# Strassen block products for the gate and up matrices of two feed-forwards, and 268-token pieces, in a one-core hybrid encoder step

## The chip, the cores and the metric

The kernel runs on one core of a Trainium2 chip. What counts is the device time of one execution in microseconds (us), as the median of the runs.

## The reference, cut to what matters

One layer of a streaming encoder works on 1072 tokens: 16 meta tokens, 1024 prompt frames and 32 frames of a running stream, each with 1024 features.

```python
def ffn_step(h, g, b, wg, wu, wd):          # wg, wu: 1024 x 2816, wd: 2816 x 1024
    return layer_norm(ALPHA * h + 0.5 * ((silu(h @ wg) * (h @ wu)) @ wd), g, b)

h = ffn_step(h, ln1_g, ln1_b, ffn1_wg, ffn1_wu, ffn1_wd)
# a sparse attention and a recurrence on h give oa and ob (512 features each)
mixed = (sigmoid(ga) * (oa @ w_a_proj) + sigmoid(gb) * (ob @ w_b_proj)) @ w_out
h = layer_norm(ALPHA * h + mixed, ln2_g, ln2_b)
h = ffn_step(h, ln3_g, ln3_b, ffn2_wg, ffn2_wu, ffn2_wd)
```

Everything is float32. The kernel makes each float32 product out of three products of rounded parts: with x = hi + lo and w = hi + lo it sums hi·hi, hi·lo and lo·hi (`product3`, L67 to L71; all its matmuls carry these three lines in the profile). The hi parts are copies to the type fp32r, the lo parts are what the copy left.

## The kernel before, in words

Activations lie with features on the 128 partitions and tokens along the free axis: `y` is 128 x 8 x 1072. `CHUNKS` (L34) cuts the tokens into 384, 384 and 304. The program has three stages, each with its instructions written out per engine and ordered by semaphores: `front` (L518: load, first feed-forward, first norm) with `index_and_project`, which goes on in the same block; `mixers`, untouched by the change; and `back` (L2215: the mixers' output, second norm, second feed-forward, last norm).

**A feed-forward** (`Ffn`, L316) goes through the 2816 hidden features in 11 groups of 256. Groups 1 to 9 are a loop on each engine (`pe_middle` L464, `act_middle`, `pool_groups`, `dve_middle`); groups 0 and 10 are written out, interleaved with what stands before and after.

- TensorE: for each of two hidden tiles and three chunks, 24 matmuls for gate (`ffn_psg`) and 24 for up (`ffn_psu`) (`up_half`, L424), then for each chunk 8 results of the down product with 6 matmuls each (`down`, L446; `ffn_psd`, two banks). That is 288 and 144 matmuls.
- ScalarE: hi parts of the weights (L377, L383) and silu (L390).
- VectorE: gate times up (L480), the hidden's hi and lo part (L485, L487), and the sum of each down result into `y` (`sums`, L494; L505).
- GpSimd: lo parts of the weights (L405, L409), in pieces of 128 x 2048.
- SyncE: one load of 1 MB each of gate, up and down weights per group (`loads`, L357).

**The mixers' output** in `back` goes through pairs of feature tiles, four pairs: per pair, `up(i, x)` for six combinations of chunk and tile (24 matmuls each), `mix` on VectorE (L2477: five instructions), and `down(i, n)` for three chunks (48 matmuls each, L2408), summed into `y` by L2509 and L2512. The tiles of `w_out` come through one raw tile: load, `split_down` on ScalarE (L2306; from the second pair on it waits for the pair's last down product), `rest_down` on GpSimd (L2367), and only then the next load. The first of them also waits until all lo parts of the operands are made (L2521).

**A norm** (`Norm`, L204) takes a chunk through mean (8 matmuls), `centre` (VectorE, two instructions), `squares` (ScalarE, four), variance (8 matmuls), `deviation` (ScalarE), `scale` (VectorE, a reciprocal and two products), `heads` (ScalarE, eight scalings and two hi parts) and `rests` (VectorE, two lo parts). The last norm (`LastNorm`) turns `y` back to rows, tile of 128 tokens by tile (nine): two `bn_stats` (L748), factors, normalise on ScalarE, gamma on GpSimd, beta on VectorE (L766), store.

In the last group of either feed-forward the products go chunk by chunk, so that the sums of chunk 0 are done while chunks 1 and 2 are still multiplied.

## Time and profile before

| what | value |
|---|---|
| three runs | 2806.72, 2808.49, 2813.4 us |
| median | 2808.49 us |
| span of the profiled execution, first to last instruction | 2812.3 us |
| the span less the median | 3.8 us |
| TensorE busy | 2667.0 us, 95% of the span |

The span is that of one execution, and nothing that the profile shows lies around it; it is inside the range of the three runs. Times in the rows are microseconds from the first instruction unless a column says ns. A row of the timeline has start, duration, engine, line, operation, out<-in, shape and count. Matmuls overlap: the duration of one is not its cost, the distance between two starts is.

### The profile page before, as it was taken

The page shows a single profiled execution, that of the slowest core. Times are in us where ns is not written, and L with a number is a line of the kernel's source. Part 1 is how long each engine was busy: PE and PEld are TensorE (multiplying, and loading weights), DVE is VectorE, ACT ScalarE, POOL GpSimd, SP SyncE. Part 2 cuts the span into 40 slices and gives each one's busy share as a digit, 9 for nine tenths or more (in the row PEclk, how much of TensorE's full clock was granted, in tenths as well). Part 3 has the DMA queues.
Part 4 walks back from the last instruction along what each step waited for, and adds up shares of the span by engine and source line. Part 5 has one row for each costly group of instructions (what it writes and reads, how often), then busy time and mean ns, then how long its engine had stood idle before and what let it go on. Part 6 is the DMA issues. An engine that isn't in the chain of part 4 may idle for free. (4 is left out here: it accounts for less than half of the span.)

```text
span 2812.3 us, 41153 instructions
## 1 busy us (share of the span) xinstructions
PE 2667.0 (95%) x16196; PEld 2582.1 (92%) x16196; DVE 1343.4 (48%) x2866; ACT 682.8 (24%) x1096; POOL 518.7 (18%) x196
## 2 busy tenths in 40 slices
PE   8999999999989999999989986999999999999996
PEld 7999999999978889999988876987899999999995
DVE  3333333333335679999536574556533333333336
ACT  4111111111025553222535563002411111111103
POOL 0211111111101111222211221111111111111113
PEclk9999999999999999999989898999999999999997
DMA  4111111111012112222220004320111111111101
GB/s 153 46 45 45 45 45 45 45 45 45 17 38 71 27 31 54 93 93 93 69 94 2 9 1 129 116 80 23 45 46 45 45 45 45 45 45 45 45 15 62
DMA packets 148045, 149.15 MB, mean 53 GB/s; under 512 B 20529, under 2 KB 134801, under 8 KB 147937
## 3 DMA queue, kind: packets, MB, share of 16 engines
q1 hardware_dynamic: 144480, 134.48, 15.6%
q10 hardware_dynamic: 3456, 13.17, 1.2%
q8 instruction: 74, 1.21, 0.2%
q14 instruction: 35, 0.28, 0.0%
HBM read 123.82 MB, written 23.79 MB: 52 GB/s over the span
## 5 line engine op out<-in xcount | busy, mean ns | idle before, releaser
L480 DVE TENSOR_TENSOR ffn_prod<-ffn_gate,ffn_psu 128x384 f32<-128x384 f32 x132 | 69.5, 526 | 800.7 <-ACT ffn_gate L390 795.1
L390 ACT ACTIVATE ffn_gate<-ffn_psg 128x384 f32<-128x384 f32 x132 | 61.8, 468 | 1260.9 <-PE ffn_psu L71 1260.8
L69 PE MATMUL ffn_psd<-ffn_hid_hi,ffn_dn_hi 128*128 128x384 f32 (+1 forms) x1056 | 354.5, 336 | 12.7 <-DVE y L505 10.9
L505 DVE TENSOR_TENSOR y<-y,ffn_psd 128x384 f32<-128x384 f32 (+1 forms) x480 | 250.9, 526 | 218.5 <-PE ffn_psd L71 218.5
L69 PE MATMUL ffn_psg<-h_hi,ffn_up_hi 128*128 128x384 f32 (+1 forms) x1056 | 346.5, 328 | 7.9 <-DVE ffn_up_lo L405 6.2
L69 PE MATMUL ixp_ps<-h_hi,ixp_hi 128*128 128x384 f32 (+1 forms) x1032 | 340.2, 330 | 13.9 <-DVE h_lo L293 3.9
L71 PE MATMUL ffn_psd<-ffn_hid_hi,ffn_dn_lo 128*128 128x384 f32 (+1 forms) x1056 | 344.5, 326 | 0.0
L70 PE MATMUL ffn_psd<-ffn_hid_lo,ffn_dn_hi 128*128 128x384 f32 (+1 forms) x1056 | 344.2, 326 | 0.0
L70 PE MATMUL ffn_psg<-h_lo,ffn_up_hi 128*128 128x384 f32 (+1 forms) x1056 | 344.2, 326 | 0.0
L69 PE MATMUL ffn_psu<-h_hi,ffn_up_hi 128*128 128x384 f32 (+1 forms) x1056 | 344.0, 326 | 0.0
L71 PE MATMUL ffn_psg<-h_hi,ffn_up_lo 128*128 128x384 f32 (+1 forms) x1056 | 343.2, 325 | 0.0
L71 PE MATMUL ffn_psu<-h_hi,ffn_up_lo 128*128 128x384 f32 (+1 forms) x1056 | 343.0, 325 | 0.0
L70 PE MATMUL ffn_psu<-h_lo,ffn_up_hi 128*128 128x384 f32 (+1 forms) x1056 | 342.1, 324 | 0.0
L70 PE MATMUL ixp_ps<-h_lo,ixp_hi 128*128 128x384 f32 (+1 forms) x1032 | 337.7, 327 | 0.0
L71 PE MATMUL ixp_ps<-h_hi,ixp_lo 128*128 128x384 f32 (+1 forms) x1032 | 336.9, 326 | 0.0
L409 POOL TENSOR_TENSOR ffn_dn_lo<-ffn_dn_raw,ffn_dn_hi 128x2048 fp32r<-128x2048 f32 x22 | 101.7, 4624 | 912.6 <-ACT ffn_dn_hi L383 912.6
L405 POOL TENSOR_TENSOR ffn_up_lo<-ffn_up_raw,ffn_up_hi 128x2048 fp32r<-128x2048 f32 x42 | 194.3, 4627 | 333.6 <-ACT ffn_up_hi L377 333.6
L69 PEld LDWEIGHTS ffn_psd<-ffn_hid_hi,ffn_dn_hi 128*128 128x128 f32 x1056 | 198.9, 188 | 28.4 <-DVE y L505 18.1
L863 POOL TENSOR_TENSOR ixp_lo<-ixp_raw,ixp_hi 128x1024 fp32r<-128x1024 f32 x43 | 111.8, 2601 | 548.7 <-ACT ixp_hi L858 548.7
L69 PEld LDWEIGHTS ixp_ps<-h_hi,ixp_hi 128*128 128x128 f32 x1032 | 195.7, 190 | 15.5 <-issue 6.7
L69 PEld LDWEIGHTS ffn_psg<-h_hi,ffn_up_hi 128*128 128x128 f32 x1056 | 199.2, 189 | 8.8 <-DVE ffn_up_lo L405 6.4
L70 PEld LDWEIGHTS ffn_psd<-ffn_hid_lo,ffn_dn_hi 128*128 128x128 f32 x1056 | 199.6, 189 | 0.3
(327 smaller groups left out, 4935.2 us busy)
## 6 DMA issues: line engine op xcount, KB each, us to landing
ffn_dn_raw<-in_ffn_wd SPq DMA_DIRECT2D x22, 1024.0 KB, 4.9
ffn_up_raw<-in_ffn_wg SPq DMA_DIRECT2D x20, 1024.0 KB, 5.5
ffn_up_raw<-in_ffn_wu SPq DMA_DIRECT2D x20, 1024.0 KB, 7.9
ixp_raw<-in_w_in SPq DMA_DIRECT2D x39, 512.0 KB, 3.8
spill<-y ACTq DMA_DIRECT2D x24, 536.0 KB, 2.7
mo_sig<-spill SPq DMA_DIRECT2D x32, 192.0 KB, 3.8
mo_dn_raw<-in_w_out SPq DMA_DIRECT2D x8, 512.0 KB, 3.5
y_spill<-y SPq DMA_DIRECT2D x2, 1536.0 KB, 7.0
```

The source lines that it names most:

```text
L69: pe.matmul(out, w_hi, x_hi, start=first, stop=False)
L70: pe.matmul(out, w_hi, x_lo, start=False, stop=False)
L71: return pe.matmul(out, w_lo, x_hi, start=False, stop=last)
L390: act.activation(self.gate[:, k % 2, 0:w], self.ps_gate[k % banks][:, 0:w], ACT.Silu).then_inc(self.silu_done, 1)
L405: eng.tensor_tensor(self.up_lo[:, j], self.up_view(j), self.up_hi[:, j].bitcast(F32), ALU.subtract).then_inc(self.up_lo_done, 1)
L409: pool.tensor_tensor(self.dn_lo[:], self.dn_raw[:], self.dn_hi[:].bitcast(F32), ALU.subtract).then_inc(self.dn_lo_done, 1)
L480: dve.tensor_tensor(self.prod[:, k % 2, 0:w], self.gate[:, k % 2, 0:w], self.ps_up[k % banks][:, 0:w], ALU.mult).then_inc(self.prod_done, 1)
L505: dve.tensor_tensor(y, y, self.ps_dn[o % 2][:, 0:w], ALU.add).then_inc(self.y_done, 1)
L863: pool.tensor_tensor(self.lo[b], self.raw[:, n % 2], self.hi[b].bitcast(F32), ALU.subtract).then_inc(self.lo_done, 1)
```

## The change

The gate product and the up product of a group become Strassen's seven block products, in Winograd's form: the weight block (1024 features x 256 hidden) and the activations are each cut into 2 x 2 blocks, by half of the features and hidden tile, and by half of the features and token piece. Pieces are 268 tokens (`PIECES`, four), taken in two pairs (s = 0, 1). An operand of a product is a block or a sum of blocks; the seven activation operands are made once, in group 0, and stay; the seven weight operands are made for each matrix in each group. Each product has 12 matmuls (four feature tiles, three parts) of 268 columns. Results are collected in two PSUM banks per pair of pieces, copied out and added to by ScalarE and VectorE.

```diff
+PW = 268
+PIECES = [(PW * p, PW) for p in range(T // PW)]
+NP = len(PIECES)
...
+    STEADY = [(o, s) for o in range(7) for s in range(2)]
+    START = [(0, 0), (1, 0), (2, 0), (3, 0), (4, 0), (5, 0), (0, 1), (1, 1), (2, 1), (3, 1), (6, 0), (4, 1), (5, 1), (6, 1)]
+    SLOTS, OPERANDS, RESULTS = 6, 18, 60
...
+    DOWN = [(2 * q + o, 2 * s + t) for q in range(4) for t in range(2) for o in range(2) for s in range(2)]
+    DOWN_LAST = [(o, p) for p in range(NP) for o in range(KD)]
...
+    def loads(self, sp):
+        def rest(i):
+            sp.wait_ge(self.wlo_done, i * self.OPERANDS + 7)
+            self.load_up(sp, i, 1)
+            sp.wait_ge(self.wlo_done, i * self.OPERANDS + 14)
+            self.load_down(sp, i)
...
+    def add(self, dve, i, u, k):
+        a11, a12, a21, a22 = (self.raw[:, h:h + 4, j * P:(j + 1) * P] for h, j in ((0, 0), (4, 0), (0, 1), (4, 1)))
...
+    def x_sums(self, dve, s, ks=range(4)):
...
+            out, a, b = ((t3, b22, b12), (t1, b12, b11), (t2, b22, t1), (t4, b21, t2))[k]
+            dve.tensor_tensor(out, a, b, ALU.subtract).then_inc(self.xsum_done, 1)
...
+    def product(self, pe, i, u, o, s):
+        first = isinstance(i, int) and i == 0
+        if s == 0 or (first and u == 0):
+            pe.wait_ge(self.wlo_done, i * self.OPERANDS + (7 * u + o + 1))
+        if first and u == 0:
+            pe.wait_ge(self.xlo_done[o], s + 1)
+        if o == 0 and u == 0 and not first:
+            pe.wait_ge(self.y_done, i * 32 - (2 if s == 0 else 0))
+        done = i * 4 + (2 * u + s + 1)
+        if o >= 2:
+            pe.wait_ge({2: self.d0, 3: self.c11, 4: self.u2, 5: self.d2, 6: self.c22}[o], done)
+        out = self.bank(u, "D" if o in (0, 2, 5) else "A", s)
+        hi, lo = self.operand(self.w_hi, 7 * u + o), self.operand(self.w_lo, 7 * u + o)
+        x_hi, x_lo = self.cols(self.x_hi, o, s), self.cols(self.x_lo, o, s)
+        for k in range(4):
+            pe.matmul(out, hi[:, k, :], x_hi[:, k, :], start=k == 0 and o in (0, 1, 2), stop=False, skip_group_check=True)
+            pe.matmul(out, hi[:, k, :], x_lo[:, k, :], start=False, stop=False, skip_group_check=True)
+            mm = pe.matmul(out, lo[:, k, :], x_hi[:, k, :], start=False, stop=k == 3, skip_group_check=True)
+        mm.then_inc(self.mm, 1)
...
+    def down(self, pe, i, x, order):
+        o, p = order[x]
...
+        pe.wait_ge(self.hid_done, i * 8 + {0: 5, 1: 7, 2: 6, 3: 8}[p])
+        pe.wait_ge(self.wlo_done, i * self.OPERANDS + (15 + q))
+        if x >= 4:
+            pe.wait_ge(self.y_done, i * 32 + (x - 3))
...
+    def pe_group(self, pe, i):
+        self.pe_up(pe, i, 0)
+        self.pe_up(pe, i, 1)
+        for x in range(32):
+            self.down(pe, i, x, self.DOWN)
...
+    def dve_up(self, dve, i):
+        for b, part in (("11", self.c11_sum), ("22", self.c22_sum), ("21", self.c21_sum), ("12", None)):
+            for s in range(2):
+                if part:
+                    part(dve, i, 1, s)
+                self.prod(dve, i, b, s)
+            for s in range(2):
+                self.hid_rest(dve, i, b, s)
```

Per group the other engines have: ScalarE 18 hi parts of 128 x 512 (`split`), 12 copies out of PSUM (`d0_copy`, `d2_copy`, `u2_copy`), 8 silu and 8 hi parts of the hidden (`hid_head`), all of 268 columns; VectorE 12 sums of results (`c11_sum`, `c22_sum`, `c21_sum`), 8 products, 8 lo parts (`hid_rest`), 32 sums into `y`, of 268 columns each, and 8 weight sums of 128 x 512 (`add`); GpSimd 18 lo parts of 128 x 512 (`rest`). The down results use four PSUM banks. Gate, up and down weights go one after the other through one raw tile of 1 MB.

In group 0 the activation operands are made between the products: for each s four sums (`x_sums`), seven hi parts (`x_head`) and seven lo parts (`x_rest`), all of 4 x 268 columns. The lo parts are divided between VectorE and GpSimd. From `front`:

```diff
+        f.x_sums(dve, 0)
+        f.x_rest(dve, 0, 2)
+        f.c11_sum(dve, 0, 0, 0)
+        f.x_rest(dve, 0, 3)
+        f.x_rest(dve, 0, 4)
...
+    def pool_start(self, pool):
+        self.x_rest(pool, 0, 5)
+        self.x_rest(pool, 0, 6)
+        self.rest(pool, 0, 6)
+        for o in range(4, 7):
+            self.x_rest(pool, 1, o)
```

The norms and the mixers' output work on the four pieces. Per pair TensorE has eight `up` and four `down`:

```diff
-            for x in range(3):
-                up(i, x)
-            down(i, 0)
-            up(i, 3)
...
+        for i in range(PAIRS - 1):
+            up(i, 0)
+            for n in range(NP):
+                up(i, 2 * n + 1)
+                if n + 1 < NP:
+                    up(i, 2 * n + 2)
+                down(i, n)
...
+        for n in range(NP):
+            if n + 1 < NP:
+                up(i, 2 * n + 3)
+            pe.wait_ge(y_done, DOWNS * i + KD * (n + 1))
+            norm.mean(pe, n)
+            if n + 2 < NP:
+                up(i, 2 * n + 4)
+            if n + 1 < NP:
+                down(i, n + 1)
+                norm.variance(pe, n)
+        for x, (o, s) in enumerate(f.START):
+            f.product(pe, 0, 0, o, s)
+            if x == 3:
+                norm.variance(pe, NP - 1)
```

On VectorE the last pair has, in this order, `mix` 0 to 2, sums of piece 0, `mix` 3, centre 0, `mix` 4, sums 1, two weight sums, `mix` 5, scale 0, centre 1, `mix` 6, sums 2, two weight sums, `mix` 7, scale 1, centre 2, sums 3; on ScalarE the third weight split of group 0 stands ahead of the squares of piece 1. The last group of a feed-forward makes all its products first and then the down results piece by piece (`DOWN_LAST`); means, variances and turns stand between them. In the last norm VectorE takes tiles 0 to 3 among these sums and tiles 4 to 8 behind them.

## Rows read from the trace of the kernel before

**Rows 1.** The page's head and its TensorE line of part 1.

```profile
span 2812.3 us, 41153 instructions
...
PE 2667.0 (95%) x16196; PEld 2582.1 (92%) x16196; DVE 1343.4 (48%) x2866; ACT 682.8 (24%) x1096; POOL 518.7 (18%) x196
```

**Rows 2.** Stages: length, busy time of each engine, granted clock, DMA share, GB/s.

```profile
17.63:97.03 79.40, 77.89 (x481) 76.89 (x482) 29.29 (x48) 21.67 (x23) 13.83 (x3) 0.98 0.30 98
...
1730.50:1899.50 169.00, 146.59 (x864) 143.99 (x865) 98.55 (x166) 18.75 (x17) 30.07 (x16) 0.95 0.43 131
1899.50:1972.10 72.60, 65.96 (x338) 58.28 (x337) 43.50 (x63) 20.19 (x22) 15.18 (x5) 0.95 0.07 23
1972.10:2060.10 88.00, 85.98 (x482) 80.68 (x481) 44.89 (x54) 32.05 (x40) 14.63 (x4) 0.98 0.19 60
2060.10:2701.40 641.30, 638.99 (x3890) 632.34 (x3889) 204.99 (x378) 73.95 (x81) 124.41 (x27) 1.00 0.13 43
2701.40:2812.30 110.90, 83.38 (x506) 80.42 (x504) 52.81 (x97) 24.55 (x30) 25.77 (x10) 0.87 0.11 40
```

**Rows 3.** Timeline of TensorE: first matmuls of a group, its down part, the next group.

```profile
310.73 0.34 PE L69 MATMUL ffn_psg<-h_hi,ffn_up_hi 128*128 128x384 f32 x1
...
357.57 0.34 PE L69 MATMUL ffn_psd<-ffn_hid_hi,ffn_dn_hi 128*128 128x384 f32 x1
...
381.97 0.34 PE L69 MATMUL ffn_psg<-h_hi,ffn_up_hi 128*128 128x384 f32 x1
```

**Rows 4.** Timeline of TensorE: twelve matmuls of 304 columns; 264 columns, three steps.

```profile
1795.95 0.30 PE L69 MATMUL mo_psd<-mo_mix_hi,mo_dn_hi 128*128 128x304 f32 x1
...
1797.46 0.30 PE L71 MATMUL mo_psd<-mo_mix_hi,mo_dn_lo 128*128 128x304 f32 x1
...
1543.52 0.29 PE L813 MATMUL mx_s<-ka_lo,mx_stack 128*128 128x264 f32 x1
...
1543.88 0.27 PE L1943 MATMUL mx_t<-ident,mx_prob 128*128 128x128 f32 x1
```

**Rows 5.** Groups by line and shape, VectorE and ScalarE: busy us, mean ns, idle before.

```profile
L505 DVE TENSOR_TENSOR y<-y,ffn_psd 128x384 f32<-128x384 f32 x320 | 175.6, 554 | 153.4 <-PE ffn_psd L71 153.4
L505 DVE TENSOR_TENSOR y<-y,ffn_psd 128x304 f32<-128x304 f32 x160 | 75.2, 471 | 65.1 <-PE ffn_psd L71 65.1
...
L2489 DVE TENSOR_TENSOR mo_pa<-mo_pa,mo_pb 128x384 f32<-128x384 f32 x16 | 13.3, 831 | 0.5
...
L200 DVE TENSOR_TENSOR h_lo<-y,h_hi 128x1024 fp32r<-128x1024 f32 x8 | 9.8, 1225 | 17.5 <-ACT y L195 17.5
...
L858 ACT ACTIVATE ixp_hi<-ixp_raw 128x1024 fp32r<-128x1024 f32 x43 | 45.3, 1058 | 11.1 <-ACT y L882 11.0
...
L1004 ACT ACTIVATE rc_grow<-y 128x268 f32<-128x268 f32 x32 | 12.3, 426 | 14.1 <-DVE rq L1051 11.6 <-DVE rc_kk L1051 2.5
```

**Rows 6.** Timeline of ScalarE and GpSimd: the two w_out tiles after the first pair.

```profile
1797.86 1.06 ACT L2306 ACTIVATE mo_dn_hi<-mo_dn_raw 128x1024 fp32r<-128x1024 f32 x1 [1.17 <-PE mo_psd L71]
...
1806.65 2.40 POOL L2367 TENSOR_TENSOR mo_dn_lo<-mo_dn_raw,mo_dn_hi 128x1024 fp32r<-128x1024 f32 x1 [4.92 <-ACT mo_dn_hi L2306]
```

**Rows 7.** TensorE's waits: us in total, times, longest.

```profile
PE mo_psd L69 <- POOL mo_dn_lo L2367: 12.2, 1, 12.2
PE ffn_psd L69 <- DVE y L505: 10.9, 22, 4.7
...
PE mo_psd L69 <- DVE mo_mix_lo L2497: 7.5, 4, 2.4
```

**Rows 8.** Chain of waits at the end: the last sum, then two tiles of the last norm.

```profile
2779.43 0.47 DVE y L505
...
2790.17 1.22 DVE ln_st L748 x2
...
2793.85 1.22 DVE ln_st L748 x2
```

More of the change, by code:

```diff
@@ L385, in silu @@
-    def silu(self, act, i, k, n, banks=3, first=False):
-        act.wait_ge(self.up_mm, i * 6 + (k + 1))
-        if not (first and k < 2):
-            act.wait_ge(self.prod_done, i * 6 + (k - 1))
-        w = CHUNKS[n][1]
-        act.activation(self.gate[:, k % 2, 0:w], self.ps_gate[k % banks][:, 0:w], ACT.Silu).then_inc(self.silu_done, 1)
+        self.raw, self.raw_dn = at(c.RAW, "raw", [P, KD, 2 * P]), at(c.RAW, "raw_dn", [P, 2, D])
+        self.w_hi = [at(c.RING + 4096 * r, f"wh{r}", [P, 512], F32R) for r in range(self.SLOTS)]
@@ new lines, in c21_sum, with silu @@
+    def c21_sum(self, dve, i, u, s):
+        dve.wait_ge(self.mm, self.at(i, u, 5, s))
+        dve.wait_ge(self.u2, i * 4 + (2 * u + s + 1))
+        out = self.block((self.gate, self.up)[u], "21", s)
+        dve.tensor_tensor(out, out, self.bank(u, "D", s), ALU.add).then_inc(self.c21, 1)
+    def silu(self, act, i, b, s):
+        out = self.block(self.gate, b, s)
+        if b == "12":
+            act.wait_ge(self.mm, self.at(i, 0, 6, s))
+            src = self.bank(0, "A", s)
+        else:
+            act.wait_ge({"11": self.c11, "22": self.c22, "21": self.c21}[b], i * 4 + (s + 1))
+            src = out
+        act.activation(out, src, ACT.Silu).then_inc(self.silu_done, 1)
@@ new lines, in prod, with hid_head @@
+    def prod(self, dve, i, b, s):
+        dve.wait_ge(self.silu_done, i * 8 + 8)
+        out, gate = self.block(self.up, b, s), self.block(self.gate, b, s)
+        if b == "12":
+            dve.wait_ge(self.mm, self.at(i, 1, 6, s))
+            src = self.bank(1, "A", s)
+        else:
+            dve.wait_ge({"11": self.c11, "22": self.c22, "21": self.c21}[b], i * 4 + (s + 3))
+            src = out
+        dve.tensor_tensor(out, gate, src, ALU.mult).then_inc(self.prod_done, 1)
+    def hid_head(self, act, i, b, s):
+        act.wait_ge(self.prod_done, i * 8 + (self.HIDDEN.index((b, s)) + 1))
+        act.activation(self.block(self.hid_hi, b, s), self.block(self.up, b, s), ACT.Copy).then_inc(self.hhi_done, 1)
@@ L539, in _ @@
         ld.identity(pool)
-        f.pool_groups(pool)
+        for idx in range(6):
+            f.rest(pool, 0, idx)
+        pool.wait_ge(ld.turned, 9)
+        f.pool_start(pool)
+        f.pool_middle(pool)
         norm.constants(pool)
@@ L646, in front @@
+        f.dve_middle(dve)
+        f.dve_gate(dve, L)
+        f.dve_up(dve, L)
+        for x in range(32):
+            f.sums(dve, L, x, f.DOWN_LAST)
+            if x in (17, 25):
+                norm.scale(dve, x // 8 - 2)
+            if x in (9, 17, 25):
+                norm.centre(dve, x // 8 - 1)
     return f, norm
 class LastNorm:
-    PAIR = [2, 2, 2, 0, 1, 2, 0, 1, 2]
-    BEFORE = {1: 0, 2: 1, 5: 2, 6: 3, 7: 4, 8: 5}
+    PAIR = [4, 6, 4, 6, 4, 6, 0, 2, 4]
+    BEFORE = {2: 0, 3: 1, 4: 2, 5: 3, 8: 4}
@@ L655 @@
+    PIECE = [0, 0, 1, 1, 2, 2, 3, 3, 3]
     NT = len(TT)
@@ L1493, in _ @@
         norm.rests(dve, 0)
-        norm.scale(dve, 1)
-        norm.centre(dve, 2)
         norm.rests(dve, 1)
         norm.scale(dve, 2)
+        norm.centre(dve, 3)
         norm.rests(dve, 2)
+        norm.scale(dve, 3)
+        norm.rests(dve, 3)
         for n in range(4):
@@ L2544, in _ @@
+        i = PAIRS - 1
+        mix(i, 0)
+        mix(i, 1)
+        mix(i, 2)
+        sums(i, 0)
+        mix(i, 3)
+        norm.centre(dve, 0)
+        mix(i, 4)
+        sums(i, 1)
+        f.add(dve, 0, 0, 0)
+        f.add(dve, 0, 0, 1)
+        mix(i, 5)
+        norm.scale(dve, 0)
+        norm.centre(dve, 1)
+        mix(i, 6)
+        sums(i, 2)
+        f.add(dve, 0, 0, 2)
+        f.add(dve, 0, 0, 3)
+        mix(i, 7)
         norm.scale(dve, 1)
         norm.centre(dve, 2)
-        f.hidden(dve, 0, 0, 0, 0, first=True)
@@ L2571, in _ @@
+        f.dve_up(dve, L)
+        for x in range(32):
+            f.sums(dve, L, x, f.DOWN_LAST)
+            if x >= 15 and x % 4 == 3 and x < 31:
+                ln.dve_step(dve, x // 4 - 3)
+        for s in range(4, ln.NT + 2):
             ln.dve_step(dve, s)
```

1013 lines of the change are left out of this document (551 added, 462 removed).

## The prediction

> **What bounds the kernel now.** I read the page's head first: TensorE is busy for 2667.0 of 2812.3 us, VectorE for half, ScalarE and GpSimd for a quarter or less [rows 1]. The windows by stage come next: the nine middle groups of a feed-forward take 641.30 us with 638.99 busy at granted clock 1.00, so TensorE alone sets 18 of the 22 groups; the mixers' output is idle for 22 us, the last pair with the norm for 6.6, the end for 27.5 [rows 2]. The timeline of one group shows how TensorE's time is made: 46.84 us for 288 matmuls of the up part, 24.40 for 144 of the down part, 71.24 in all [rows 3]. A matmul of the up part takes 162.6 ns at a mean of 357.3 columns, 0.455 ns a column. So the question is how many columns are left, whether the pace per column holds at 268, and what the new work on the other engines delays where TensorE has no long stretch to hide it. The end and the w_out chain are read from [rows 6, 8].
>
> The profiled execution is 3.8 us above the median of the runs; I sum against its span and take 3.8 off. The runs spread over 0.24%, so 0.3% is about what a measurement of this kernel can tell from no change.
>
> **Middle groups.** Gate and up become 2 x 7 products x 2 pairs of pieces x 12 = 336 matmuls, down 32 x 6 = 192: 528 of 268 columns for 432 before. In columns that is 141,504 for 154,368. No matmul of 268 columns stands in the trace. Twelve of 304 columns start 137 ns apart (0.451 a column), and three steps at 264 columns took 120 each [rows 4]. In proportion 268 gives 121 to 122; I take 122, nearest to the 264 row. The bounds are 120 and 137, the latter if the pace stops falling at 304. 528 x 0.122 = 64.4 us. Before, 144 down matmuls at the up part's pace would be 23.4, so 1.0 us goes at the hand-over from up to down; the waits for L505 (10.9 us in 22, one of 4.7 elsewhere [rows 7]) are about 0.3 per group of it. Four banks remove most of these; I keep 0.8. Group: 65.2, saving 6.05, times 18 = **-109**.
>
> What hides the rest in a group: VectorE has 60 instructions at 0.43 us (554 and 471 ns at 384 and 304 columns, 36 columns less) and 8 weight sums of 512 elements at about 0.7 (half of 1225 is 0.61; by the 831 at 384 it would be 1.1), 31.5 us; ScalarE 28 at 0.43 and 18 at 0.63, 23 us; GpSimd 18 halves of a 2.40 us instruction, 22 us [rows 5, 6]. All lie under 65. Without that cover each would cost its own length. Loads stay at three of 1 MB; at the 131 GB/s of the mixers' stage one lasts 8 us [rows 2], and by the order of rests and loads they land about 13, 33 and 47 us into the group, needed at 20.5, 41 and 65. The tightest wait is that for a result copied out between products: 0.43 and a semaphore within one product's 12 x 0.122 = 1.46 us.
>
> **First feed-forward's start.** Group 0 was 79.40 us, 77.89 busy [rows 2]. Now the 14 activation operands are made between its products. ScalarE has 14 heads at 1.1 us (1058 ns at 1024 elements [rows 5]), six copied tiles at about 1.05, 7 splits, 14 small ones: 32 us. VectorE has 17 sums and rests at 1.28 (1225 at 1024), four weight sums, six result sums: 27. GpSimd has five rests at 2.5 and seven of 1.2: 21. TensorE has only 20.5 of gate products beside this. I place the gate's end at ScalarE's 32, plus 5 for the first copy, sum, head and rest in a row, 4 for the last rest and product, 3 for waits between: 44. Then up 20.5, down 23.4, 0.8: 88.7, **+9**. Bounds: -6 (all hidden, the group as short as the others) and +20 (three engines half one after the other).
>
> **Group 10 and first norm.** -6 from the products; the norm now stands beside down results only, not beside up products, and a scale and a centre in front of sums hold banks: +1.5. **-4.5**.
>
> **Mixers' output, first three pairs.** Columns are as before, so is the pace per column. At the start TensorE waited 12.2 us for w_out's lo part [rows 7], behind three ups of 384 columns (72 x 0.174 = 12.5 us). Three ups now last 72 x 0.122 = 8.8: 3.7 more is bare, and the lo part waits for a fourth operand piece, 0.9: +4.6. At each pair's end the chain split, rest, load, split, rest took 11.2 us from the pair's last down to the second tile's lo part [rows 6]. It lay under 12.5 us of ups; under 8.8 it shows by 2.4, or by 4.8 if the load, in line on SyncE's queue behind the next pair's signals, comes 2.4 later. I take the middle, 3.6, at two boundaries: +7.2. Behind the waiting down stand the next ups, so nothing else fills it. The waits for the mixes (7.5 in 4 [rows 7]) shrink with shorter pieces, about -1.5 a pair, -4.5. Sum **+7**, bounds -5 and +20.
>
> **Last pair, second norm, group 0 of the second feed-forward.** Before 72.60 + 88.00 [rows 2]. The third boundary adds 3.6. On VectorE scale and centre (about 7 us: a reciprocal and four instructions of four tiles) stand ahead of the sums of pieces 1 and 2, and two banks let TensorE go only two results ahead: stalls of 5.6 and 5.8, less the 6.6 that idled here before, less 3 that ups cover: +1.8 to a round 78. The first gate load stands behind w_out's last lo part on SyncE, where it stood early before; that lo part is ready ahead of this pair's first down, so the round itself covers the 8 us of the load and the splits behind it. Squares of a piece are queued on ScalarE behind weight splits that wait for VectorE's weight sums. Then the operands are made as in the first start, the last piece's norm at the head of them: 88.00 to 97.7. **+15**, bounds -8 and +30.
>
> **End.** Group 10 -6. Last sum to end is 32.4 us (2779.43 to 2812.3), with six tiles of the last norm behind it at 3.68 each (2790.17 to 2793.85 [rows 8]); five are left now: -3.7. **-9.5** with small waits.
>
> Sum: -109 + 9 - 4.5 + 7 + 15 - 9.5 = -92; span 2720, median **2716**, 3.3% faster.
>
> **Pages against rows.** The rows give 162.6 ns at 357.3 columns and 137 at 304 [rows 3, 4]. The Trainium skill, TensorE: Matmul & The Clock Gate, section Back-to-back issue gap, gives a warm gap of columns over 2.4 GHz plus 2.5 ns; that is 151 and 129 ns, and the trace does not agree. By it 268 columns would be 114 ns. The same page, section LDWEIGHTS (loading the stationary operand), has a weight load of 128 columns last 128/1.2, about 107 ns as an estimate; no row here has shorter matmuls at full pace that would show it as a floor.
>
> **Rivals.**
>
> *Starts cost nothing* (0.10): the two first groups and the norms keep TensorE fed, so the lower bounds hold: -6, -5 and -8 instead of +9, +7 and +15 are 50 us off the forecast, 2666. For it: VectorE and ScalarE sums are under 35 us. Against: each product in these groups needs operands from three engines in a row.
>
> *Hand-overs in each group* (0.16): three engines' results stand between products now: gate to up, up to down, group to group. One such hand-over cost 1.0 us before [rows 3]; three more of them in 18 groups are 54 us, 2770. For it: copies out must fit in 1.46 us and VectorE has the sums into `y`, the sums of results and the weight sums in one queue. L2489, with both inputs in SBUF, took 831 ns against 554 with one in PSUM [rows 5]; eight weight sums and eight hidden rests per group are of that kind, beside 18 GpSimd instructions of 1.2 us. If each of the 16 waited for one of them, VectorE had 20 us more, 51 of 65. Against: that is still under TensorE. The Trainium skill, SBUF — State Buffer, section SBUF: two separate sides, says that a VectorE instruction with two SBUF inputs and a GpSimd instruction that reads SBUF lock each other out of a shared pair of ports for whole instructions; the 831 agrees, though these rows don't show a lock.
>
> *Pace in proportion to 2.4 GHz* (0.02): at 114 ns, 528 x 8 ns x 18 = 76 us less: 2640. Rows speak against it. It is the issue-gap rule above.
>
> *Slower: the pace stops falling* (0.06). Every matmul also loads its 128 weight columns; PEld is busy for 92% of the span [rows 1], and if load and issue, not columns, set the step below 304 columns, it stays at 137. Then a group is 528 x 0.137 + 0.8 = 73.1, 1.9 longer than before: 18 groups +34, and with the starts and the ends' -6 terms gone about +70: near 2880. It decides from (71.24 - 0.8)/528 = 133 ns. Against it: 120 at 264 columns, though only three steps. Of the 0.06, 0.04 lies slower, 0.02 near no change (133 to 134).
>
> The forecast keeps 0.66.
>
> **Range.** 2675 to 2775: the forecast's own bounds are a pace of 120 (-19) to 125 (+29) and the starts' and mixers' bounds, which don't all fall together; the top takes in the hand-over case at 2770, the bottom most of the way to 2666. Left out: the pace that stops, the 2.4 GHz pace and half of the costless starts. Chances: faster 0.94, same 0.02, slower 0.04.
>
> **What would show it.** In the timeline of TensorE: 268-column steps of 122 ns, groups of 65.2 us; at 125 a group is 1.6 longer. In the windows: first group about 88, nine middle groups about 587, last pair 78, next group 98. In the waits: the wait for w_out's lo parts rises from 12.2 to 17 and comes back at each pair with 2.4 to 4.8; waits for copies and result sums (the copies of the first block, the sums into c11 and c22) stay under 0.3 us each if the forecast holds, 1 us each if the hand-over case does. At the end, the last sum stands 29 us before the end. Wrong would be a 304-like step, a middle group that waits for weights' lo parts (ring of six slots, loads through one raw tile), or a first group under 80.

## The result, and the profile after

| what | before | after |
|---|---|---|
| median of four runs each | 2807.95 us | 2779.35 us (2776.34 to 2786.36) |
| ratio | 1 | 0.9907, 95% interval 0.9886 to 0.9928 |
| span of the profiled execution | 2812.3 us | 2784.7 us |
| TensorE busy | 2667.0 us, 95% | 2568.4 us, 92% |

The change makes the kernel 28.6 us faster, where 92 were forecast (2716 us, range 2675 to 2775): right in sign, outside the range, under a third of the gain. The head of the page of after:

```profile
span 2784.7 us, 51434 instructions
...
PE 2568.4 (92%) x18756; PEld 2497.5 (90%) x18756; DVE 1633.1 (59%) x3541; ACT 978.3 (35%) x1954; POOL 786.2 (28%) x538
```

TensorE is busy for 98.6 us less, and most of that has come back as waiting. Where the time goes is seen in the windows of after by stage (length; busy time of PE, PEld, DVE, ACT, POOL; granted clock, DMA share, GB/s), against [rows 2]:

```profile
16.75:118.02 101.27, 81.45 (x576) 79.39 (x577) 62.81 (x85) 40.37 (x73) 44.69 (x26) 0.87 0.10 32
118.02:713.17 595.15, 587.87 (x4754) 585.95 (x4753) 301.32 (x612) 192.12 (x414) 216.57 (x162) 1.00 0.14 48
713.17:817.71 104.54, 95.92 (x642) 89.72 (x641) 59.15 (x83) 44.99 (x81) 29.18 (x19) 0.95 0.22 64
817.71:1702.77 885.06, 823.37 (x5222) 779.46 (x5220) 615.11 (x1626) 377.55 (x760) 154.70 (x93) 0.96 0.16 50
1702.77:1885.95 183.18, 149.19 (x1152) 147.26 (x1153) 104.55 (x222) 19.72 (x19) 28.81 (x16) 0.94 0.37 111
1885.95:1984.11 98.16, 82.20 (x498) 75.23 (x497) 53.54 (x93) 26.66 (x43) 14.49 (x9) 0.91 0.05 17
1984.11:2087.69 103.58, 81.27 (x546) 77.41 (x545) 69.00 (x89) 43.30 (x79) 37.48 (x22) 0.85 0.10 31
2087.69:2683.00 595.31, 588.04 (x4754) 586.11 (x4753) 301.69 (x612) 192.48 (x414) 216.62 (x162) 1.00 0.14 48
2683.00:2784.70 101.70, 74.33 (x602) 72.82 (x600) 61.01 (x119) 32.90 (x60) 39.02 (x22) 0.91 0.21 75
```

Four rows of before in the same view are needed beside them, cut at the first projection, the first product of the second feed-forward and the mixers' output:

```profile
738.33:836.41 98.08, 88.98 (x482) 81.69 (x481) 37.04 (x52) 22.25 (x28) 9.53 (x5) 0.97 0.05 11
836.41:1730.52 894.11, 834.90 (x5253) 790.75 (x5253) 621.41 (x1627) 385.98 (x766) 160.16 (x95) 0.95 0.17 52
1899.50:1981.19 81.69, 75.05 (x371) 64.15 (x369) 46.99 (x66) 22.45 (x25) 15.97 (x5) 0.96 0.14 46
1981.19:2060.10 78.91, 76.89 (x450) 74.81 (x449) 41.39 (x52) 29.79 (x37) 13.84 (x3) 0.98 0.13 40
```

Term by term, stage of after less stage of before:

| term of the sum | forecast | measured |
|---|---|---|
| 18 middle groups | -109 | -92.1 (595.15 + 595.31 - 2 x 641.30) |
| first feed-forward's start | +9 | +21.0 (101.27 - 79.40, begun 0.88 earlier) |
| group 10, first norm | -4.5 | -2.6 (with the whole stage behind it, to which norm work moved: 989.60 - 992.19; -3.0 up to the first index step: 174.34 - 177.31) |
| mixers' output, three pairs | +7 | +14.2 (183.18 - 169.0) |
| last pair, norm, second start | +15 | +41.1 (98.16 + 103.58 - 81.69 - 78.91) |
| end | -9.5 | -9.2 (101.70 - 110.90) |
| sum | -92 | -27.6 |

The steady group of after in TensorE's timeline: its first matmul, the last of the up part, the first of the down part with the wait before it, the next group:

```profile
184.11 0.29 PE L504 MATMUL ffn_ps<-ffn_xh,ffn_wh 128*128 128x268 f32 x1
...
225.34 0.29 PE L506 MATMUL ffn_ps<-ffn_xh,ffn_wl 128*128 128x268 f32 x1
226.44 0.39 PE L72 MATMUL ffn_ps<-ffn_hid_hi,ffn_wh 128*128 128x268 f32 x1 [0.81 <-DVE ffn_hid_lo L602]
...
250.23 0.29 PE L504 MATMUL ffn_ps<-ffn_xh,ffn_wh 128*128 128x268 f32 x1
```

A group is 66.12 us (65.2 forecast). From 184.11 to 225.34 are 335 steps of 123.1 ns; then 1.10 us pass where a step is 0.12, so the hand-over from up to down costs 0.97 in every group. TensorE's longest waits over the whole of after (us in total, times, longest), against [rows 7]:

```profile
PE ffn_ps L72 <- POOL mo_dn_lo L2631: 24.4, 4, 17.5
PE ffn_ps L504 <- DVE ffn_xl L481: 20.3, 5, 6.8
PE ffn_ps L72 <- DVE ffn_hid_lo L602: 20.2, 22, 2.9
PE ffn_ps L504 <- issue: 18.5, 8, 5.5
...
PE ffn_ps L72 <- DVE y L2764: 11.7, 5, 4.1
...
PE ffn_ps L236 <- ACT ln_sq L251: 6.6, 3, 3.0
```

Most of each stands in one stage: w_out's lo parts in the mixers' output, the lo parts of activation operands (L481) in the two starts, the hidden's lo part in each group, sums and squares in the last pair. "issue" is time for which the profile names no releaser; its share in the two starts, behind the first product, is 7.8 and 10.6 us:

```profile
PE ffn_ps L504 <- DVE ffn_xl L481: 9.2, 3, 4.5
PE ffn_ps L504 <- issue: 7.8, 3, 5.5
```

```profile
PE ffn_ps L504 <- issue: 10.6, 5, 3.5
```

The timelines name it: each of these eight waits ends about 0.1 us behind a lo part of an operand, all three in the first start and three of the five in the second behind one that GpSimd made. My theory: the block products cost what they should, and what is lost stands in the fixed order of the other engines' queues, mostly VectorE's. Rivals: the chains are that long in themselves; VectorE and GpSimd hold each other up; the pieces or the granted clock take the time.

Totals carry noise: the stage from the first projection to the mixers' output, which no experiment touches, lay between 875.43 and 888.66 us in the thirteen profiled executions of after and the experiments. So an edit is read in its own stage.

### The profile page after: what moved, and what is told of

Read it like the earlier page. It is cut to its first block and busy times, and to the rows that moved or that the text cites. A ratio compares the mean times of both kernels' runs of the same rounds, so it can differ in the third digit from the quotient of the medians.

```text
span 2784.7 us, 51434 instructions
## 1 busy us (share of the span) xinstructions
PE 2568.4 (92%) x18756; PEld 2497.5 (90%) x18756; DVE 1633.1 (59%) x3541; ACT 978.3 (35%) x1954; POOL 786.2 (28%) x538
## 5 line engine op out<-in xcount | busy, mean ns | idle before, releaser
L504 PE MATMUL ffn_ps<-ffn_xh,ffn_wh 128*128 128x268 f32 x2464 | 712.2, 289 | 42.8 <-DVE ffn_xl L481 20.3
L505 PE MATMUL ffn_ps<-ffn_xl,ffn_wh 128*128 128x268 f32 x2464 | 709.8, 288 | 0.0
L506 PE MATMUL ffn_ps<-ffn_xh,ffn_wl 128*128 128x268 f32 x2464 | 709.7, 288 | 0.0
L423 POOL TENSOR_TENSOR ffn_wl<-ffn_raw,ffn_wh 128x512 fp32r<-128x512 f32 x264 | 348.8, 1340 | 648.7 <-ACT ffn_wh L419 648.7
L504 PEld LDWEIGHTS ffn_ps<-ffn_xh,ffn_wh 128*128 128x128 f32 x2464 | 470.1, 191 | 46.5 <-issue 46.3
L505 PEld LDWEIGHTS ffn_ps<-ffn_xl,ffn_wh 128*128 128x128 f32 x2464 | 469.6, 191 | 0.1
L506 PEld LDWEIGHTS ffn_ps<-ffn_xh,ffn_wl 128*128 128x128 f32 x2464 | 469.4, 190 | 0.0
L72 PE MATMUL ffn_ps<-ffn_hid_hi,ffn_wh 128*128 128x268 f32 x1408 | 407.5, 289 | 28.0 <-DVE ffn_hid_lo L602 20.2
L73 PE MATMUL ffn_ps<-ffn_hid_lo,ffn_wh 128*128 128x268 f32 x1408 | 405.6, 288 | 0.0
L74 PE MATMUL ffn_ps<-ffn_hid_hi,ffn_wl 128*128 128x268 f32 x1408 | 403.7, 287 | 0.0
L616 DVE TENSOR_TENSOR y<-y,ffn_ps 128x268 f32<-128x268 f32 x640 | 265.4, 431 | 140.4 <-PE ffn_ps L74 140.0
L72 PEld LDWEIGHTS ffn_ps<-ffn_hid_hi,ffn_wh 128*128 128x128 f32 x1408 | 267.1, 190 | 33.4 <-issue 23.8
```

Of the source, the lines that this page charges most:

```text
L72: pe.matmul(out, w_hi, x_hi, start=first, stop=False)
L73: pe.matmul(out, w_hi, x_lo, start=False, stop=False)
L74: return pe.matmul(out, w_lo, x_hi, start=False, stop=last)
L423: pool.tensor_tensor(self.operand(self.w_lo, idx), self.source(idx), self.operand(self.w_hi, idx).bitcast(F32), ALU.subtract).then_inc(sel ...
L504: pe.matmul(out, hi[:, k, :], x_hi[:, k, :], start=k == 0 and o in (0, 1, 2), stop=False, skip_group_check=True)
L505: pe.matmul(out, hi[:, k, :], x_lo[:, k, :], start=False, stop=False, skip_group_check=True)
```

## The experiments

### The hand-over in each group: e1, e1b, e1d, e1e

**e1**: the hidden's block 21 goes ahead of block 22 on VectorE, and with it its hi parts on ScalarE and the counts that the down part waits for.

```diff
-    HIDDEN = [(b, s) for b in ("11", "22", "21", "12") for s in range(2)]
+    HIDDEN = [(b, s) for b in ("11", "21", "22", "12") for s in range(2)]
...
-                self.prod(dve, i, b, s)
-            for s in range(2):
-                self.hid_rest(dve, i, b, s)
+                if b != "22":
+                    self.prod(dve, i, b, s)
+            if b == "21":
+                for s in range(2):
+                    self.hid_rest(dve, i, "21", s)
+                for s in range(2):
+                    self.prod(dve, i, "22", s)
+            if b != "22":
+                for s in range(2):
+                    self.hid_rest(dve, i, "22" if b == "21" else b, s)
```

> Edit: in each group VectorE takes the sum and products of the hidden's block 21 before the lo parts (L602) of block 22. Theory: the 0.97 us that TensorE waits between the up and the down part of every middle group comes from VectorE's queue, where the sum of block 21 stands behind two lo parts of block 22 that last 1.52 us each beside GpSimd's lo parts, for 0.43 alone. Then the hand-over falls under 0.2 us, a middle group from 66.13 to about 65.2, and the time by 17 to 20 us. Rival: the wait is the bare length of sum, product, hi part and lo part behind the last products; then a middle group stays at 66.1 and the time within 3 us of 2779.

Measured: 2774.82 us, ratio 0.9876 (0.9859 to 0.9893). The up part fell from 42.33 to 41.37 us in every group, so the 0.97 us went, but the down part rose from 23.8 to 24.4: nine groups take 592.03 and 592.58, 5.9 us less in all instead of 17. The waits of e1 show what came in its place:

```profile
PE ffn_ps L72 <- DVE y L616: 17.9, 22, 4.5
...
PE ffn_ps L72 <- DVE ffn_hid_lo L602: 0.4, 1, 0.4
```

The fifth down result now waits for the sum (L616) of the first, which stands behind the last lo parts in the same queue. The rival fell (the length was no bare chain), and the theory's number too.

**e1b** leaves the order and holds GpSimd back instead.

```diff
     def rest(self, pool, i, idx):
+        if idx == 14:
+            pool.wait_ge(self.hid_done, i * 8 + 4)
```

> Edit: GpSimd's first lo part of the down weights waits until the lo parts of the hidden's block 22 are done; VectorE's order stays. Theory that GpSimd's instruction stretches VectorE's: the two L602 of block 22 fall from 1.52 to about 0.43 us, VectorE reaches the sum of block 21 some 1.9 us sooner, and the hand-over falls from 0.97 to under 0.4 us, unless the later down weights become the next wait (then the wait is for L423 and not for L602). Rival, that VectorE's instruction is slow by itself there: L602 stays at 1.5 us and the group at 66.1.

The stretch ahead of the down part in VectorE's and GpSimd's timelines, first of after, then of e1b (x2: two in a row, their time together):

```profile
220.30 0.44 DVE L594 TENSOR_TENSOR ffn_up<-ffn_gate,ffn_up 128x268 f32<-128x268 f32 x1
220.66 2.97 DVE L602 TENSOR_TENSOR ffn_hid_lo<-ffn_up,ffn_hid_hi 128x268 fp32r<-128x268 f32 x2
223.56 0.42 DVE L573 TENSOR_TENSOR ffn_up<-ffn_up,ffn_ps 128x268 f32<-128x268 f32 x1
...
219.09 5.70 POOL L423 TENSOR_TENSOR ffn_wl<-ffn_raw_dn,ffn_wh 128x512 fp32r<-128x512 f32 x4 [5.95 <-ACT ffn_wh L419]
```

```profile
220.20 1.02 DVE L604 TENSOR_TENSOR ffn_hid_lo<-ffn_up,ffn_hid_hi 128x268 fp32r<-128x268 f32 x2
...
221.66 1.30 DVE L596 TENSOR_TENSOR ffn_up<-ffn_gate,ffn_up 128x268 f32<-128x268 f32 x1
...
224.33 2.95 DVE L604 TENSOR_TENSOR ffn_hid_lo<-ffn_up,ffn_hid_hi 128x268 fp32r<-128x268 f32 x2
...
221.37 5.61 POOL L425 TENSOR_TENSOR ffn_wl<-ffn_raw_dn,ffn_wh 128x512 fp32r<-128x512 f32 x4 [8.70 <-ACT ffn_wh L419]
```

With GpSimd silent two lo parts took 1.02 us for 2.97, as the first theory said; then GpSimd ran beside the product (1.30 for 0.44) and the lo parts of the next block, which took 2.95. The stretch moves with GpSimd's instructions. The hand-over stayed at 0.97, the down part grew to 24.4, and the one run gave 2795.22 us: a stretch that cannot be avoided should lie where nobody waits.

**e1d**: e1, and GpSimd's last two down lo parts wait for the hidden.

```diff
     def rest(self, pool, i, idx):
+        if idx == 16:
+            pool.wait_ge(self.hid_done, i * 8 + 8)
```

> Edit: as e1_hidden_order, and GpSimd's lo parts of the last two down operands of a group wait until all lo parts of the hidden are done. Theory: what e1 left (the fifth down result waits 0.63 us for the sum of the first) is VectorE's queue stretched by GpSimd's lo parts (products of 1.28 and 0.99 us for 0.43). Without them in that stretch the wait goes: a middle group falls from 65.8 (e1) to 65.2 us, the time to about 2763 to 2770. Rival: the queue is too long even unstretched, then the group stays at 65.7 or more; or the later lo parts delay the next load and show as a wait for L423 or the weight sums.

Measured: 2768.05 us, 0.9861 (0.9833 to 0.9889); nine groups 592.42 and 591.81, as in e1. The rival held: the next gate load came later, and two weight sums in the middle of the down part now lay beside GpSimd's lo parts (the second 1.67 us in each group, 0.69 in most of after), with a pause of 0.60 us of TensorE behind them.

**e1e**: e1, the first eight down results from pieces 0 and 2, and four sums ahead of the last lo parts.

```diff
-    DOWN = [(2 * q + o, 2 * s + t) for q in range(4) for t in range(2) for o in range(2) for s in range(2)]
+    DOWN = [(4 * r + 2 * q + o, 2 * s + t) for r in range(2) for t in range(2) for q in range(2) for o in range(2) for s in range(2)]
...
+                if b == "12" and i is not self.LAST:
+                    self.sums(dve, i, 2 + s, self.DOWN)
...
                     self.hid_rest(dve, i, "22" if b == "21" else b, s)
+                    if b == "21" and i is not self.LAST:
+                        self.sums(dve, i, s, self.DOWN)
...
-        for x in range(32):
+        for x in range(4, 32):
             self.sums(dve, i, x, self.DOWN)
```

> Edit: as e1_hidden_order, and VectorE takes the sums of the first four down results before the lo parts of the hidden's last block, while TensorE takes the first eight down results from the two pieces whose hidden is ready first. Theory that only the order in VectorE's queue costs the steady groups: with the sums in time no wait is left, a middle group takes 41.37 + 23.8 = 65.2 us (66.13 in the changed kernel, 65.8 in e1), 17 us less than the changed kernel over 18 groups. Rival, that a wait of 0.6 us comes back at another place in each group as it did twice: group 65.7 or more.

Measured: 2758.11 us, 0.9825 (0.981 to 0.984). Nine groups in the windows of e1e:

```profile
114.03:698.97 584.94, 584.94 (x4754) 584.94 (x4753) 286.80 (x612) 193.74 (x414) 211.81 (x162) 1.00 0.15 49
```

TensorE is busy for all of it. A group is 64.99 us, 18 of them take 20.6 us less than in after. Every instruction is still there: a change of order alone, of VectorE's queue and of the down results on TensorE, takes the steady loss away. What stands beside GpSimd's lo parts changed with it: VectorE is busy for 286.80 us in nine groups, for 301.32 in after, and its lo parts of the hidden take 568 ns in the mean for 812. Which part of the gain is the order and which the shorter instructions, these runs don't tell.

### The mixers' output: e2

```diff
-            if t >= 1:
-                sp.wait_ge(dn_lo_done, t)
-            sp.dma_start(dn_raw[:], wo[:, t, :].rearrange("p (n m) -> p n m", m=P)).then_inc(dn_in, 16)
+            if t >= 2:
+                sp.wait_ge(dn_lo_done, t - 1)
+            sp.dma_start(dn_raw[t % 2][:], wo[:, t, :].rearrange("p (n m) -> p n m", m=P)).then_inc(dn_in[t % 2], 16)
```

> Edit: w_out's tiles come through two raw tiles instead of one. Theory: the serial chain split, lo part, load, split, lo part shows at each pair's end because three ups of 268 columns are shorter than it; with two raw tiles it loses the load and one step, about 4 to 5 us, so the three waits of 2.3 us go, the first wait falls from 17.5 to 12 or 13, and pairs 2 and 3 take 52.3 instead of 54.57 us each: 11 to 12 us less in all. Rival: the pairs are longer because of shorter pieces (mixes and sums in VectorE's queue); then the waits go over to the mixes and a pair keeps at least 54.

Measured: 2778.31 us, 0.9899 (0.9882 to 0.9915), the same as after within the intervals. Most of the waits did go: in the first three pairs of after w_out's lo parts cost 22.2 us in three waits, in e2

```profile
PE ffn_ps L72 <- POOL mo_dn_lo L2632: 16.5, 1, 16.5
```

but pairs 2 and 3 take 54.13 and 54.37 us, for 54.57. The last down part of pair 2, in the windows of after and then of e2, shows where it went:

```profile
1825.35:1831.39 6.04, 6.04 (x49) 6.04 (x49) 3.03 (x7) 1.06 (x1) 0.25 (x1) 1.00 0.58 169
```

```profile
1820.08:1827.64 7.56, 7.56 (x48) 7.56 (x49) 3.04 (x7) 1.06 (x1) 0.72 (x1) 0.77 0.67 204
```

The same 48 matmuls took 1.5 us more at a granted clock of 0.77 for 1.00. The last down parts of pairs 1 and 3 took 1.4 and 1.5 us more in the same way. So both sides missed: the wait for w_out at the pairs' ends was real and is all but gone, no wait for mixes grew, and in this execution the clock took most of it back. The first wait fell by 1.0 only, and by the program's order it also stands behind the operands' lo parts.

### The last pair: e3, e3b

```diff
-        norm.scale(dve, 0)
         norm.centre(dve, 1)
         mix(i, 6)
         sums(i, 2)
+        norm.scale(dve, 0)
         f.add(dve, 0, 0, 2)
         f.add(dve, 0, 0, 3)
-        mix(i, 7)
         norm.scale(dve, 1)
+        mix(i, 7)
```

> Edit: in the last pair VectorE scales piece 0 only behind the sums of piece 2, and piece 1 before the last mix. Theory: the last pair is 16 us longer than before because scale and centre stand ahead of the sums while two banks let TensorE go only two results ahead: the third down part falls from 13.96 to 8 or less, the fourth from 12.08 to about 10, the stretch from the last pair's start to the next products from 98.2 to 88 to 92. Rival: the stalls come from the chain through the norm itself (mean, centre, squares, variance); then they move to the variances and the stretch stays over 95.

Measured (one run): 2779.29 us. The third down part rose from 13.96 to 16.97 us, the fourth fell from 12.08 to 7.38; the stretch took 97.33 for 98.16, as the rival had it. The waits in it:

```profile
PE ffn_ps L236 <- ACT ln_sq L251: 11.9, 2, 9.4
PE ffn_ps L72 <- DVE y L2764: 3.2, 3, 1.1
```

For after the same two read 5.5 in 2 and 8.3 in 3. The sums are in time, the squares no more: on ScalarE they stand behind weight splits that wait for weight sums that now stand behind the scale. **e3b** turns that order too:

```diff
         norm.deviation(act, 0)
+        norm.squares(act, 1)
         for q in range(2):
             norm.shift(act, 0, q)
-        for idx in range(3, 5):
-            f.split(act, 0, idx)
-        norm.squares(act, 1)
         norm.deviation(act, 1)
-        f.split(act, 0, 5)
+        for idx in range(3, 6):
+            f.split(act, 0, idx)
```

> Edit: as e3_scale_later, and ScalarE makes the squares of piece 1 before the shift of piece 0 and before two weight splits. Theory: the 9.6 us that the variance of piece 1 waited in e3 are ScalarE's queue (squares behind splits behind weight sums behind the scale): that wait falls under 3 us and the last pair to the next products from 97.3 to 89 to 92. Rival, that the norm's chain is that long by itself, or that the granted clock takes it back: 95 or more.

Measured (one run): 2778.26 us; the stretch took 91.62 us, 6.5 less than in after, in the range of the theory. What is left is one wait that e3's edit had made:

```profile
PE ffn_ps L72 <- DVE mo_mix_lo L2748: 6.2, 1, 6.2
PE ffn_ps L236 <- ACT ln_sq L251: 2.5, 1, 2.5
```

the last mix now stands behind the scale of piece 1.

### The starts: e4, e5, e6

**e4**, on ScalarE in the first feed-forward's group 0:

```diff
         f.x_head(act, 0, 4)
+        f.x_head(act, 0, 5)
+        f.split(act, 0, 5)
         f.d2_copy(act, 0, 0, 0)
-        f.u2_copy(act, 0, 0, 0)
-        f.silu(act, 0, "11", 0)
         ld.copies(act, 5)
         ld.copies(act, 6)
-        f.x_head(act, 0, 5)
-        f.split(act, 0, 5)
+        f.u2_copy(act, 0, 0, 0)
```

the seventh's hi part goes ahead of the second pair's, and silu of the first block behind the turned tiles 7 and 8.

> Edit: in the first feed-forward's group 0 ScalarE makes the hi part of the sixth operand (and the seventh) before the copies of results, silu and the turned tiles 7 and 8. Theory: the group is long (101.3 us) because operands stand in ScalarE's queue behind work that itself waits for products; the sixth product pair's operand was ready to be split 9 us before it was. Then group 0 falls by 5 to 9 us. Rival: the group is bound by the sum of operand work on VectorE and GpSimd, whose instructions stretch each other; then the wait moves to the next operand and group 0 falls by less than 2 us.

**e5** adds, on VectorE:

```diff
-        f.c21_sum(dve, 0, 0, 0)
         f.x_rest(dve, 1, 1)
         dve.wait_ge(ld.y_done, 9)
         f.x_sums(dve, 1)
+        f.c21_sum(dve, 0, 0, 0)
```

> Edit: as e4_heads_first, and in the first feed-forward VectorE makes the four operand sums of the second pair of pieces before the sum of a result (c21) that waits for the sixth product. Theory of queues in order: the 4.7 us wait for the third operand of the second pair goes, since that sum stood 4 to 5 us behind c21; group 0 falls from 95.8 to 90 to 92. Rival, that the operand work of VectorE and GpSimd bounds it: under 2 us.

**e6**, from after: `x_rest` (0, 5), (0, 6), (1, 4), (1, 5), (1, 6) go from GpSimd's queue to VectorE's, in both feed-forwards (in the first behind an added wait for the last turned tile).

> Edit: the five lo parts of activation operands that GpSimd makes in each first group are made by VectorE; all else as in the changed kernel. Theory that GpSimd and VectorE stretch each other and that this sets the starts: VectorE's lo parts fall from 2.0 to 2.3 to 1.27 us where they lay beside them, and both first groups are 5 us or more shorter. Theory of queues in order: the five stand in VectorE's queue behind sums of results that wait for products; the groups change by less than 3 us either way.

Measured: e4 2775.5 us, 0.9892 (0.9875 to 0.9908); e5 2771.01, 0.9866 (0.9849 to 0.9883); e6, one run, 2762.89. Group 0 of the first feed-forward in the windows of e4, then e5, then both starts of e6:

```profile
15.30:111.10 95.80, 80.16 (x576) 78.40 (x577) 63.65 (x85) 40.77 (x74) 46.97 (x27) 0.90 0.13 41
```

```profile
14.39:108.50 94.11, 79.78 (x577) 77.98 (x577) 68.05 (x85) 40.82 (x74) 49.36 (x27) 0.90 0.14 45
```

```profile
15.16:112.00 96.84, 80.56 (x577) 79.09 (x578) 69.09 (x90) 40.73 (x74) 33.42 (x22) 0.88 0.13 41
1968.37:2063.40 95.03, 76.37 (x547) 73.53 (x545) 70.07 (x94) 43.16 (x79) 24.82 (x17) 0.93 0.11 34
```

Where the first start was not edited (after, e1b, e2, e3, e3b) it took 98.9 to 101.7 us, the second (after, e2, e4, e5) 98.1 to 103.6. So e4 gave 3 to 6 us, at the lower edge of its theory; e5 1.7 more, on its rival's side and less than the unedited starts differ among themselves; e6 2 to 5 in the first and 3 to 9 in the second, between its two theories. Order and GpSimd's share both seem to cost there, though each gain is near that spread. e6 cannot tell the stretch from the plain length: a lo part is 1.27 us on VectorE alone, 2.46 to 3.50 on GpSimd.

### Together: e8, e9

> All edits together: e1e, e2, e3b, e5, and the five lo parts on VectorE as in e6. If they add up by stage: middle groups 17 us less than the changed kernel, first group of the first feed-forward 8 to 11, pairs and last pair 8 to 12, first group of the second 4 to 8, in all 37 to 48: 2731 to 2742 us, 0.973 to 0.977 of the kernel before. If the granted clock takes half of the removed waits back: 2745 to 2757.

Measured: 2723.02 us (2721.03 to 2734.01), ratio 0.9706 (0.9693 to 0.9719) to the kernel before: 56 us under after, more than the edits promised. Its stages in the windows of e8, the profiled run being the longest of its five:

```profile
15.05:103.43 88.38, 78.50 (x576) 77.03 (x577) 67.05 (x90) 41.12 (x74) 34.34 (x22) 0.91 0.14 45
...
1677.89:1859.93 182.04, 152.09 (x1152) 150.25 (x1153) 105.42 (x222) 19.48 (x19) 30.61 (x16) 0.92 0.39 115
1859.93:1949.44 89.51, 77.50 (x498) 71.16 (x497) 56.30 (x93) 26.65 (x43) 13.94 (x9) 0.96 0.04 13
1949.44:2044.91 95.47, 78.66 (x547) 75.24 (x545) 69.39 (x94) 43.54 (x79) 24.66 (x17) 0.89 0.11 34
```

The first start is 12.9 us shorter than in after, the middle groups (584.94 each nine, as in e1e) 20.6, the last pair 8.7, the second start 8.1, the mixers' output 1.1: no instruction of the change was taken out. The median lies 7 us above the forecast of 2716; the group (64.99 us for 65.2) and the first start (88.38 for 88.7, though some 7 of it are the clock, which the working left out) are at the length that the working gave them, the last pair and the second start together still 9 us above theirs.

**e9** is e8 with the norm of pieces 2 and 3 put behind the operands of the first two pieces; VectorE's part of the edit, cut:

```diff
-        norm.scale(dve, 2)
         f.x_rest(dve, 0, 2)
         f.x_sums(dve, 0, [1, 2])
         f.c11_sum(dve, 0, 0, 0)
-        norm.centre(dve, 3)
         f.x_sums(dve, 0, [3])
         f.x_rest(dve, 0, 3)
         f.x_rest(dve, 0, 4)
+        norm.scale(dve, 2)
+        norm.centre(dve, 3)
...
```

> Edit: e8_all, and at the second feed-forward's start the scale of piece 2 and the centre of piece 3 stand behind the operands of the first pair of pieces on VectorE, the shift of piece 2 and the squares of piece 3 behind their hi parts on ScalarE, and TensorE takes the variance of piece 3 behind the sixth product. Theory of queues in order: the first group there is still 95 us because the norm of the second pair stands ahead of operands that TensorE needs first; it falls to 86 to 91. Rival, that the work of the norm and of the operands together is what it takes, so that the wait moves to the second pair's products: 93 or more.

Measured: 2723.19 us, 0.9692 (0.9673 to 0.9711), no different from e8; the second start took 94.24 us for 95.47. Here the rival is right: the order of norm and operands gives nothing more. The sixth product began 8.4 us sooner behind the first one than in e8, the second pair's first product only 2.1: the time moved to the second pair's products.

## Why the prediction was wrong

The step that failed is the one from each engine's sum of work to TensorE's time: "All lie under 65" in the groups, "I place the gate's end at ScalarE's 32" with small allowances in the starts, squares without a term in the last pair. What the runs showed in its place: single results came late because of what stood ahead of them in another engine's queue, in part stretched beside GpSimd, and the edits together, none of which takes an instruction out, gave back 56 of the 63 us between forecast and result. Beside it a term is missing, TensorE's clock.

**Middle groups** (17 of the 64 us missed, by the table). "I take 122" was the step: the pace is 123.1 ns, which on 528 matmuls is 0.6 us a group, "I keep 0.8" for the hand-over was 0.97, and the down part took 0.18 more than in e1e. The 0.8 was near by luck. It came from "1.0 us goes at the hand-over" in the kernel before, and there TensorE goes from up to down in one step, from this row to the first of the down part in [rows 3]:

```profile
357.43 0.30 PE L71 MATMUL ffn_psu<-h_hi,ffn_up_lo 128*128 128x304 f32 x1
...
360.08 0.44 PE L69 MATMUL ffn_psd<-ffn_hid_hi,ffn_dn_hi 128*128 128x384 f32 x1 [0.26 <-DVE y L505]
```

The 1.0 was in the down part, at the third result (0.60 us for a step of 0.17) and, in smaller pieces, later ones; the wait at the hand-over of after is a new one. The hand-over rival, priced from the same 1.0, gave three per group; there is one. The group that the working described, gapless but for its pace, exists: it is e1e's, 64.99. What failed behind the 0.8 is "All lie under 65": VectorE's sum is far below TensorE's, and yet one block's sum stood behind two stretched lo parts at the moment when TensorE wanted it. I had priced the stretch (20 us a group at most) against the length of the group, not against the few microseconds ahead of a hand-over.

**Starts** (12 and 15 us). "I place the gate's end ... 44" added ScalarE's total and small allowances; the gate's last product ended some 55 us after the first one began, 11 later, and the down part began at 77.45. The busy totals I had summed were near; the queues weren't walked. In the first start products waited for the operands' lo parts, 9.2 us in 3 for VectorE's and 7.8 in 3 for GpSimd's. These stood behind copies, silu and sums of results which themselves waited for products; e4 shows one such place, e6, in one run, that five of the operands cost less on VectorE than on GpSimd. In the second start e9 shows that this order is not all: 94 us remain, with norm and operands both on VectorE (69 us busy there in e8).

Part of it is the clock, which the working left at 1.00: the granted clock is 0.87 and 0.85 in the two starts of after, 0.98 before. At 17.34 us after's matmuls start 0.22 us apart, at the lower of the two levels, for 0.123 in the groups:

```profile
17.34 0.43 PE L506 MATMUL ffn_ps<-ffn_xh,ffn_wl 128*128 128x268 f32 x1
17.56 0.43 PE L504 MATMUL ffn_ps<-ffn_xh,ffn_wh 128*128 128x268 f32 x1
```

Going through the starts matmul by matmul, I put a distance up to about twice the steady one down to the clock, a longer one to a wait: the first start of after has some 9 us of the former and 22 of the latter, the second 9 and 26; before 2 each of both. By the same estimate the last pair has 7 and 18, before 2 and 8. So some 19 of the 64 us missed are the clock in these three stages, for which the working has no term. In the first start the clock fell at 29.1, 42.8 and 56.5 us, each time inside one of the long waits. If the waits bring the clock down, as this order suggests, a wait costs about 1.4 times its length in the starts; e8 does not confirm the factor, since its first start has 11 us less of waits and 2 less of the clock.

**Last pair** (11 us). The stalls "5.6 and 5.8, ... less 3 that ups cover", 8.4 in all, were right: 8.3 us in three waits for sums, for 6.3 before; and w_out's wait of 2.2 us stayed under its 3.6. Wrong was that the squares behind weight splits had no term: they added 5.5 where I had left them to the next round. The clock (0.91 for 0.96) added another 5 by the estimate above. e3 and e3b show that the place, VectorE's scale, was right, and that one queue can't be mended alone.

**Mixers' output** (7 us). The w_out term was right: 22.2 us of waits for 12.2 before, 10.0 more (4.6 and 7.2 forecast). Wrong was "-1.5 a pair" for the mixes: 6.7 us in 3 waits for 7.2 before. Sums waited 2.7 us more, and the pace per column, 123.1 / 268 = 0.459 ns for 0.455, adds 1 to 2 us that "so is the pace" had at none.

**Group 10 and the end** came within 2 us (group 10's -2.6 holds the noise of the stage behind it; up to the first index step it is -3.0); from the last sum (about 2754.8) to the end are 30 us, 29 forecast.

The range failed because every large term missed on the same side. The upper bounds of both starts (11 and 15 us above the forecast) and of the mixers' output (13) give 2755 together; the 17 of the middle groups, and the second start with its pair, which at +41.1 went 11 past its own bound of +30, make the rest. Two causes, queues in order and the clock, stood behind several terms at once.

The issue-gap rule of the Trainium skill (TensorE: Matmul & The Clock Gate, section Back-to-back issue gap), which that section sets apart from the pace of a stream, gave an estimate of 114 ns for 268 columns; the trace shows 123.1 and does not agree, as it did not at 304. The pace did not stop falling at 304 columns either, so the slower rival is out.

**Open:** why the granted clock fell in e2's last down parts and not in after's; whether the waits bring it down in the starts; how much of e6 is the stretch; what a shorter second start would need.

## What to carry to other kernels

A gain on the bound engine is paid out only if every other queue is in order for it: sum the work of each engine, and then walk each queue through the few microseconds ahead of every hand-over, writing down what the engine is doing when the result it owes is asked for. When the same cause (here queues in order) stands behind several terms, their misses add up. Removing one wait is judged in its own stage and in the granted clock behind it, since the next wait in line, or the clock, often takes the gain: e2 and e3 paid nothing alone, and all edits together 56 us.

## What the runs showed of the hardware

A VectorE instruction with both inputs in SBUF takes 0.43 us alone and 1.0 to 1.5 beside GpSimd's lo parts, whichever instruction stands there, while one with an input in PSUM keeps its 0.42 (L573 above). Over the whole of after, in the groups by line and shape:

```profile
L616 DVE TENSOR_TENSOR y<-y,ffn_ps 128x268 f32<-128x268 f32 x640 | 265.4, 431 | 140.4 <-PE ffn_ps L74 140.0
L602 DVE TENSOR_TENSOR ffn_hid_lo<-ffn_up,ffn_hid_hi 128x268 fp32r<-128x268 f32 x176 | 135.9, 801 | 9.2 <-ACT ffn_hid_hi L598 5.2
```

The Trainium skill, SBUF — State Buffer, section SBUF: two separate sides, says that such a VectorE instruction and one of GpSimd that reads SBUF lock each other out of a shared pair of ports; the pairs of 1.02 and 2.97 us in e1b and after agree.

Unexpected was also that a stretch of 48 matmuls without a wait in it ran at 0.77 in e2 and at 1.00 in after, in both straight behind a wait of 2.25 us for the mixes. That TensorE fell because it was kept busier isn't shown: in e2 the clock fell already in pair 1, ahead of the first wait that the edit removed at a pair's end, and in e1, e1d and e3b, which leave the mixers' output as it is, it fell twice in these pairs too.
